# Choosing experts tile by tile while outputs are merged, and ScalarE for the planning's token numbers

## What was changed

- The eleven constants of the planning are loaded by the merging stage's SyncE, in its prologue, into tiles that live through both stages.
- VectorE chooses group and experts in the merging loop, tile by tile (`choose(t - 3)` in slot t, 21 chained instructions of 4 to 32 elements a partition); the last three tiles follow in the epilogue. VectorE's first four slots are unrolled, not two. The order of the comparison and the multiplication by a rank is one instruction now.
- `token_at` is written by ScalarE, one activation for each tile with the token number as its scale, not by GpSimd, one instruction for each batch; TensorE waits for it tile by tile.
- The conversions of `block_expert`, `block_slot`, `expert_end` and `blocks_used` are ScalarE's, between batches; `block_cols` is cleared by GpSimd. The pair weights are computed by VectorE after the first batch's masks, and transposed between the first and the second batch.

```diff
@@ merge_and_route, SyncE prologue
+                for name, tile in plan_consts:
+                    sp.dma_start(tile[:], io[name]).then_inc(plan_in, 16)
@@ merge_and_route, VectorE
+            chain = Chain(dve, choice, 21)
...
+            def choose(t):
+                if fixed(t) and t == 0:
+                    dve.wait_ge(plan_in, 16 * len(plan_consts))
+                chain.tile(t)
+                bank[LOGIT].wait_free(dve, t + 1, 0)
+                at_tile = lambda a: a[:, bass.ds(t, 1), :].rearrange("p a n -> p (a n)")
+                chain(V.tensor_scalar(logit_row[:], at_tile(logits), 1.0, None, ALU.mult))
...
+                def first_max(out, x, largest, ranks, scratch):
+                    chain(V.tensor_reduce(largest, x, AX.X, ALU.max))
+                    chain(V.scalar_tensor_tensor(scratch, x, largest, ranks[:], ALU.is_equal, ALU.mult))
+                    chain(V.tensor_reduce(mv[:], scratch, AX.X, ALU.max))
+                    chain(V.tensor_scalar(out, scratch, mv[:, 0:1], None, ALU.is_equal))
+                first_max(ohg[:], lg, mg[:], rank4, vg[:])
+                chain(V.tensor_scalar(at_tile(route["sh"]), lg, mg[:, 0:1], None, ALU.subtract))
+                chain(V.tensor_tensor(chosen_le[:], le, chosen, ALU.mult))
+                chain(V.tensor_reduce(ein[:], chosen_le[:].rearrange("p g e -> p e g"), AX.X, ALU.add))
+                first_max(oh1[:], ein[:], m1, rank8, v8[:])
+                chain(V.scalar_tensor_tensor(ein[:], oh1[:], -1e30, ein[:], ALU.mult, ALU.add))
+                first_max(oh2[:], ein[:], m2, rank8, v8[:])
+                chain(V.tensor_scalar(at_tile(route["m12"]), m12[:], 1.0, None, ALU.mult))
+                for k, oh in enumerate((oh1, oh2)):
+                    chain(V.tensor_tensor(pair[k], chosen, oh[:].unsqueeze(1).to_broadcast([P, NG, NE_G]), ALU.mult))
+                chain(V.tensor_tensor(at_tile(route["both"]).rearrange("p (g e) -> p g e", g=NG), pair[0], pair[1], ALU.add))
@@ slot, after gelu(t + 2, j) and before the two halves of m_x
+                if has(t - 3):
+                    choose(t - 3)
@@ epilogue
                 for t in range(TILES - 2, TILES):
                     evac_xnT(t)
+                    choose(t - 1)
                     logit(t)
-            run_slots(dve, prologue, slot, epilogue)
+                choose(TILES - 1)
+            run_slots(dve, prologue, slot, epilogue, first=4)
@@ plan_experts, SyncE, GpSimd
-            for dst, src in LOADS:
-                sp.dma_start(dst[:], src).then_inc(consts_in, 16)
...
-            for n, (k, q) in enumerate(BATCHES):
-                pool.wait_ge(block_ready, n + 1)
-                if n >= 2:
-                    pool.wait_ge(placed, n - 1)
-                tiles = token[:, k, q * BATCH:(q + 1) * BATCH]
-                nc.gpsimd.tensor_tensor(token_at[n % 2][:, :, 0:BLOCKS], block_is[n % 2][:],
-                                        tiles.unsqueeze(2).to_broadcast([P, BATCH, BLOCKS]), ALU.mult)\
-                    .then_inc(token_ready, 1)
+            nc.gpsimd.memset(block_cols[:].rearrange("p q c -> p (q c)"), 0).then_inc(cols_set, 1)
@@ plan_experts, ScalarE
+            for n, (k, q) in enumerate(BATCHES):
+                act.wait_ge(block_ready, n + 1)
+                if n >= 2:
+                    act.wait_ge(placed, n - 1)
+                for t in range(BATCH):
+                    nc.scalar.activation(token_at[n % 2][:, t, 0:BLOCKS], block_is[n % 2][:, t, :], ACT.Copy,
+                                         scale=token[:, k, q * BATCH + t:q * BATCH + t + 1]).then_inc(token_ready, 1)
+                if n == 0:
+                    act.wait_ge(block_row_ready, 1)
+                    nc.scalar.activation(block_expert[:], b[5][0:1, 0:BLOCKS], ACT.Copy).then_inc(slots_ready, 1)
+                    for m in range(3):
+                        nc.scalar.activation(block_slot[:, m, :], b[5][0:1, 0:BLOCKS], ACT.Copy, scale=3.0, bias=float(m))\
+                            .then_inc(slots_ready, 1)
+                if n == 1:
...
+                if n == 2:
+                    act.wait_ge(wts_turned, 1)
+                    nc.scalar.activation(wtsT[:], b[6][0:2 * T, 0:P], ACT.Copy).then_inc(wtsT_ready, 1)
@@ plan_experts, TensorE
-            pe.wait_ge(consts_in, 16 * len(LOADS))
-            pe.wait_ge(both_ready, 1)
             pe.wait_ge(ones_ready, 2)
...
                 pe.wait_ge(lane_ready, n + 1)
-                pe.wait_ge(token_ready, n + 1)
                 for t in range(BATCH):
+                    pe.wait_ge(token_ready, n * BATCH + t + 1)
@@ plan_experts, VectorE: the choice for all tiles is left out; pair_weights() moves behind the first masks
+                if n == 0:
+                    pair_weights()
-
-            dve.wait_ge(block_row_ready, 1)
-            chain(V.tensor_copy(brow[:], b[5][0:1, 0:BLOCKS]))
-            chain(V.tensor_copy(block_expert[:], brow[:]))
...
+            dve.wait_ge(slots_ready, 4)
             chain(V.tensor_scalar(block_slot[:], block_slot[:], 3, None, ALU.bitwise_and))
```

More of the change, by code:

```diff
@@ L1272, in _, with merge_and_route @@
                     outputs(e, i)
-def merge_and_route(nc, io, mix_dram, y_dram, x2_dram, xn_dram, logits):
+def merge_and_route(nc, io, mix_dram, y_dram, x2_dram, xn_dram, logits, route, plan_consts):
     semaphores = []
@@ L1333, in merge_and_route @@
         norm_chain = sem("m_norm_chain")
+        vg, v8 = sb("vg", [P, NG]), sb("v8", [P, NE_G])
+        mg, mv, m12 = sb("m_mg", [P, 1]), sb("m_mv", [P, 1]), sb("m_m12", [P, 2])
+        logit_row = sb("logit_row", [P, NG + NE])
+        ohg, oh1, oh2 = sb("ohg", [P, NG]), sb("oh1", [P, NE_G]), sb("oh2", [P, NE_G])
+        chosen_le, ein = sb("chosen_le", [P, NG, NE_G]), sb("ein", [P, NE_G])
+        plan_in, choice = sem("m_plan_in"), sem("m_choice")
         SMALL = [(ident, io["ident"]), (glu_w, io["glu_w"]), (glu_b, io["glu_b"]), (w_r, io["w_r"]), (b_r, io["b_r"]),
@@ L1343, in merge_and_route, with run_slots @@
         has = lambda t: not fixed(t) or 0 <= t < TILES
-        def run_slots(engine, prologue, slot, epilogue, last=2):
+        def run_slots(engine, prologue, slot, epilogue, last=2, first=2):
             prologue()
[L1348 to L1352, removed]
+            for t in range(first):
+                slot(t, t % 2, t // 2)
+            with engine.Fori(0, (TILES - first - last) // 2) as i:
+                slot(i * 2 + first, 0, i + first // 2)
+                slot(i * 2 + (first + 1), 1, i + first // 2)
             for t in range(TILES - last, TILES):
@@ L1400, in epilogue @@
             def epilogue():
+                sp.wait_ge(plan_in, 16 * len(plan_consts))
                 for j in range(2):
@@ L1540, in logit @@
                                 ALU.add).then_inc(bank[LOGIT].free, 1)
+            chain = Chain(dve, choice, 21)
+            rank4, rank8 = (dict(plan_consts)[n] for n in ("rank4", "rank8"))
+            def choose(t):
[5 more added lines that the diff above has]
+                chain(V.tensor_scalar(logit_row[:], at_tile(logits), 1.0, None, ALU.mult))
+                lg, le = logit_row[:, 0:NG], logit_row[:, NG:NG + NE].rearrange("p (g e) -> p g e", g=NG)
+                m1, m2 = m12[:, 0:1], m12[:, 1:2]
+                pair = [route["pair"][k][:, bass.ds(t, 1), :, :].rearrange("p a g e -> p (a g) e") for k in range(2)]
+                chosen = ohg[:].unsqueeze(2).to_broadcast([P, NG, NE_G])
+                def first_max(out, x, largest, ranks, scratch):
[14 more added lines that the diff above has]
+                chain(V.tensor_tensor(at_tile(route["both"]).rearrange("p (g e) -> p g e", g=NG), pair[0], pair[1], ALU.add))
             def slot(t, j, i):
@@ L1676, in _, with plan_experts @@
             run_slots(pe, prologue, slot, epilogue)
-def plan_experts(nc, io, logits, block_cols, block_expert, block_slot, expert_end, blocks_used, x2_dram, wts_dram):
+def plan_experts(nc, io, route, consts, block_cols, block_expert, block_slot, expert_end, blocks_used, x2_dram, wts_dram):
     semaphores = []
@@ L1696, in plan_experts @@
         T = TILES
[L1697 to L1704, removed]
+        named = dict(consts)
+        before, ones, reset, ident, block_no, token, trash, lane_no, column_no = (
+            named[n] for n in ("before", "ones", "reset", "ident", "block_no", "token", "trash", "lane_no", "column_no"))
+        sh, m12, pair = route["sh"], route["m12"], route["pair"]
+        both = route["both"][:].rearrange("p t n -> p (t n)")
         eg, pg = sb("eg", [P, T, NG]), sb("pg", [P, T])
[L1706 to L1709, removed]
         dl, el = sb("p_dl", [P, T]), sb("p_el", [P, T])
-        pair = [sb(f"pair{k}", [P, T, NG, NE_G]) for k in range(2)]
-        both = sb("p_both", [P, T * NE], F32R)
         before_r, ones_r = sb("p_before_r", [P, P], F32R), sb("p_ones_r", [P, P], F32R)
@@ L1721, in plan_experts @@
```

(92 more changed lines are left out.)

## The computation

```python
g_logits = xf @ wg + bg
g_prob = softmax(g_logits);  g_sel = argmax(g_logits);  p_g = g_prob[g_sel]
e_logits = (xf @ we + be).reshape(n, 4, 8)
e_in = e_logits[g_sel]                       # the chosen group's 8 logits
top_v, top_i = top_k(e_in, 2)
w_pair = softmax(top_v) * p_g
expert_id = (g_sel * 8 + top_i).reshape(-1)  # two experts for each token
order = argsort(expert_id)
counts = bincount(expert_id, length=32)
padded = ceil(counts / 128) * 128            # each expert's rows in whole blocks
dest = pad_start[se] + arange(m) - start[se] # row of each (token, expert) pair
pad_tok = full(p_tot, n).at[dest].set(st)    # the token of each row
# then, block by block: y = (silu(xb @ w_gate[e]) * (xb @ w_up[e])) @ w_down[e]
```

## The kernel as it stood

| what | before |
|---|---|
| time, median of 3 runs | 4014.19 us (4013.31 to 4018.18) |
| the profiled execution's own time | 4012.46 us |
| its span in the profile | 4010.7 us |
| TensorE busy, whole span | 3693.2 us (92%) |
| VectorE busy, whole span | 2221.6 us (55%) |
| 1650 to 2100 us (450 us of merging): TensorE, VectorE busy | 448.8, 172.4 us |
| 2130.6 to 2203.8 us (73.2 us, planning): TensorE, VectorE, GpSimd busy | 18.2, 61.5, 19.3 us |
| granted TensorE clock in these two stretches, of full speed | 1.00, 0.50 |

### Its profile

How to read it: one execution, slowest core, us unless ns; L and a number is a source line. 1 busy time by engine, 2 the same in 40 slices (tenths; PEclk the granted TensorE clock), 3 DMA queues, 4 the chain that set the end, 5 groups by cost and what they waited for, 6 DMA issues and landing times. The chain is left out here.

```text
span 4010.7 us, 65353 instructions
## 1 busy us (share of the span) xinstructions
PE 3693.2 (92%) x19155; PEld 3058.0 (76%) x19156; DVE 2221.6 (55%) x4255; ACT 1159.6 (29%) x2505; POOL 1582.9 (39%) x1277
## 2 busy tenths in 40 slices
PE   5999999999999286999993799999999999999998
PEld 4888888888887285788883687878788887888886
DVE  4666565656656775333336745463445556544673
ACT  4333333333333112222220232333233332323232
POOL 1223232322322210000002565676566667666553
PEclk9999999999999597999995899999999999999999
DMA  3000000010000103333330766675556666655664
GB/s 123 32 21 31 21 31 21 31 31 21 31 21 21 54 0 116 117 135 132 126 124 30 263 182 191 192 214 153 178 149 196 183 205 220 202 163 155 184 204 111
DMA packets 174467, 462.98 MB, mean 115 GB/s; under 512 B 17920, under 2 KB 29124, under 8 KB 173896
## 3 DMA queue, kind: packets, MB, share of 16 engines
q1 hardware_dynamic: 144024, 362.77, 26.6%
q0 software_dynamic: 30400, 99.68, 10.4%
HBM read 341.25 MB, written 121.67 MB: 115 GB/s over the span
## 5 line engine op out<-in xcount | busy, mean ns | idle before, releaser
L2080 DVE CAST w_hi<-w_raw 128x2048 fp32r<-128x2048 f32 x192 | 304.4, 1585 | 657.4 <-ACTq L2228 343.0
L2284 PE MATMUL e_bank<-w_hi,e_xT_hi 128*128 x1520 | 615.0, 405 | 41.3 <-issue 20.7
L2285 PE MATMUL e_bank<-w_lo,e_xT_hi 128*128 x1520 | 603.4, 397 | 0.0
L2286 PE MATMUL e_bank<-w_hi,e_xT_lo 128*128 x1520 | 603.3, 397 | 0.0
L754 PE MATMUL a_bank<-a_w_hi,a_xT_hi 128*128 128x512 f32 (+1 forms) x1280 | 497.0, 388 | 36.7 <-DVE a_xT_lo L545 36.7
L2082 DVE TENSOR_TENSOR w_lo<-w_raw,w_hi 128x2048 fp32r<-128x2048 f32 x192 | 506.4, 2638 | 6.6
L756 PE MATMUL a_bank<-a_w_hi,a_xT_lo 128*128 128x512 f32 (+1 forms) x1280 | 482.7, 377 | 0.0
L755 PE MATMUL a_bank<-a_w_lo,a_xT_hi 128*128 128x512 f32 (+1 forms) x1280 | 480.1, 375 | 0.0
L2284 PEld LDWEIGHTS e_bank<-w_hi,e_xT_hi 128*128 128x128 f32 x1520 | 289.0, 190 | 117.5 <-issue 54.9
L2144 POOL DMA_INDIRECT x_dram<-ys,icol x95 | 247.5, 2605 | 264.6 <-ACTq L2231 249.1
L2286 PEld LDWEIGHTS e_bank<-w_hi,e_xT_lo 128*128 128x128 f32 x1520 | 288.4, 190 | 68.1
(11 more groups left out here) (413 smaller groups left out, 6638.3 us busy)
## 6 DMA issues: line engine op xcount, KB each, us to landing
w_raw<-in_w_gate SPq DMA_DIRECT2D x64, 1024.0 KB, 5.5
w_raw<-in_w_up SPq DMA_DIRECT2D x64, 1024.0 KB, 6.2
w_raw<-in_w_down SPq DMA_DIRECT2D x64, 1024.0 KB, 5.7
a_x<-in_x SPq DMA_DIRECT2D x32, 512.0 KB
m_x<-in_x SPq DMA_DIRECT2D x32, 512.0 KB, 4.7
x_dram<-m_x SPq DMA_DIRECT2D x32, 512.0 KB, 2.6
xn_dram<-m_xn SPq DMA_DIRECT2D x32, 512.0 KB, 3.0
w_raw<-x_dram SPq DMA_DIRECT2D x32, 512.0 KB, 5.3
```

The costliest lines, as they stand in the source:

```text
L2080: V.tensor_copy(w_hi[:, part, :], raw[r][:]).then_inc(w_hi_ready, 1)
L2284: nc.tensor.matmul(out[:], lhs_hi[:, k, :], hi, start=k == 0, stop=False)
L2285: nc.tensor.matmul(out[:], lhs_hi[:, k, :], lo, start=False, stop=False)
L2286: ins = nc.tensor.matmul(out[:], lhs_lo[:, k, :], hi, start=False, stop=k == blocks - 1)
```

## A guess before measuring

The bound changes by stage: TensorE in merging, a serial chain of small VectorE operations in planning, where TensorE is nearly idle. Savings of 14.7 and 7.4 us less 1.5 us give some 20.5 us, so 3993.5 us; range 3986 to 4003 us.

## On the chip

Change in run time: -0.66%.

The changed kernel took 3989.15 us (median of 4 runs, 3987.72 to 3994.95), the kernel before 4016.18 us (median of 4, 4013.31 to 4021.72): a ratio of 0.9934, 95% interval 0.9917 to 0.9951, which is 26.5 us (20 to 33) less. Run again on another occasion it took 3994.40 us against 4014.95 us, ratio 0.9943 (0.9927 to 0.9960), 23 us (16 to 29) less. The profiled execution took 3987.72 us, its span is 3985.9 us.

A forecast was written before the change was run, and what follows sets the result against it.

The forecast's parts named there:

- The choice for a tile fits into VectorE's waits in the merging loop: Merging loop: 21 chained VectorE operations take 5.7 us, within 7.5 us of waits a tile; at most 0.1 us delay each.
- The loads, the choice and the counting between the last logits and the count copied out: Boundary from merging to planning: 23.9 us between last logits and first count copied from PSUM become 9.2 us, saving 14.7 us.
- The wait of 0.9 us that was expected behind the last but one choice: Boundary from merging to planning: 0.9 us of waiting, counted within the 9.2 us expected after the last logits.
- The other terms: Same boundary: last tile's choice about 4.4 us, stage change 1.2 us, ScalarE conversions 0.6 us, counting 2.1 us.
- the 3.9 us that were added up: Same boundary, after the last tile's choice: 1.2 us of stage change, 0.6 us of ScalarE conversions, 2.1 us of counting.
- The eight batches of masks and token numbers up to the copy of `p_value`: Planning, first `block_is` to the copy of `p_value`: 29.4 us become 22 us, 7.4 us saved.
- the 22 us that were added up: Planning, to `p_value`: eight batches at about 2.3 us, 1.6 us of small conversions, plus filling and draining.
- A cost of 1.5 us for merging: Merging stage: loss set against the savings; loop delay 0 to 3 us, with 1 us for eleven loads at the start.
- The way to a slower kernel: Merging loop: register arithmetic stretches a choice to 11 us, TensorE waits 1.2 us for 32 tiles, about 4030 us; slower 0.04.

## Review

### Why the prediction was right

Forecast were 3993.5 us (3986 to 4003) and 20.5 us less; measured were 3989.15 us, 26.5 us less (20 to 33), and 23 us less when it was run again.

The main cause of the gain: the planning stage is a serial chain in which TensorE is nearly idle (18.2 of 73.2 us busy before), and the change took 23.7 us out of it. From the last logits to the end of planning the kernel before took 73.4 us and the changed one 49.7 us. Three cuts make it up: loading the eleven constants a stage earlier 7.0 us, choosing tile by tile in the merging loop 8.5 us (each from two kernels that differ in it alone), and ScalarE's token numbers and conversions 8.7 us. They add up to 24.2 us and not 23.7, as the wait for the loads varied by 0.5 us between the traces. At the end of merging the choice gave 1.2 us back, so the stages account for a net gain of 22.5 us, against the 20.5 forecast. That lies inside both measured intervals; the other 4.0 of the 26.5 us are not shown to belong to the change. With loads and choice early and everything else as before, the kernel took 4003.96 us, 13.6 us less than before; with ScalarE's token numbers and conversions alone it took 4005.42 us, 6.8 us less. Together that is 20.4 us; in the planning stage the two halves took off 14.1 and 8.2 us, 22.3 together against 23.7 for both. The 1.4 us between are the 0.5 us of the loads' wait and 0.9 us that the batches took longer with GpSimd once the pair weights had moved behind the first masks.

- The choice for a tile fits into VectorE's waits in the merging loop: right. It took 5.3 us a tile (5.7 assumed from GpSimd's chained pair), the waits for products fell from 7.5 to 2.5 us a tile, and the loop kept its 16.0 us a tile. With 6 more operations a tile the loop still kept it; with 21 more it took 19.0 us and merging 94 us longer. In the loop the choice is free because it ends before a limit, not because it is small.
- The loads, the choice and the counting between the last logits and the count copied out, 23.9 us to 9.2: measured 8.9, so 15.0 us against 14.7. That the total came so near is in part luck, as two errors in its terms cancel. The wait of 0.9 us that was expected behind the last but one choice lies ahead of the last logits and outside this stretch: it showed as an end of merging 1.2 us later than with the choice left in planning. The other terms made 8.3 us and came to 8.9: the last tile's choice took 4.7 us instead of 4.4, the last logits' own 0.2 us were left out, and stage change, conversions and counting took the 3.9 us that were added up.
- The eight batches of masks and token numbers up to the copy of `p_value`, 7.4 us less: mis-sized, 8.7 us measured. From the first mask to the end of the last it took 18.4 us instead of 24.9, and from there to the copy 2.2 us instead of 4.5, as the conversions no longer stand there. No run separates GpSimd's share from that of the conversions. ScalarE's activations follow each other at 0.27 us, 2.1 us a batch instead of the 2.3 assumed, and of the 22 us that were added up 20.7 came.
- A cost of 1.5 us for merging, 1 us of it for the eleven loads at its start: from the first load of the stage to the first product it took 29.8 and 30.2 us with them and 29.4 and 30.1 us without, so no price of the loads shows. In the loop the choice cost nothing either; its price for merging is the 1.2 us at the end.
- The profiled executions of the two kernels lie 24.8 us apart, 1.1 us more than the planning stage explains, and most of that lies in merging, which took 526.1 us before and 524.6 us after. The kernel before ran its second tile in 17.2 us where every other trace has 15.6 us, with TensorE's granted clock at 0.94 of full speed between 1620 and 1650 us against 1.00. Before that the engine had stood idle for most of 45 us in both kernels (9.4 us busy before, 8.9 us after). One trace of the kernel before cannot tell whether that belongs to it; it is counted as none of the change.
- The way to a slower kernel was named with a size too small. The forecast let a choice of 11 us cost 1.2 us a tile, 4030 us. Such a choice (21 more operations, 10.8 us in all) cost 3.0 us a tile and the kernel took 4081 us. What it had missed: in each tile ScalarE first squares the finished `m_x` and only then writes `mT_hi`, before which it had waited for TensorE by just 0.3 us. VectorE's `mT_lo` and TensorE's next product follow, so whatever delays `m_x` by more than 0.3 us lengthens the tile. The room was 5.3 + 2.1 + 0.3 = 7.7 us a tile, not near 10.

The measurement's scatter is as large as the change's smaller half. In the traces the stages ahead of merging, which the change does not touch, ended between 1569.9 and 1582.8 us, and by 7.6 us apart for one and the same kernel; what follows the planning took 1805.6 to 1810.0 us. In the changed kernel, traced twice, the stretches from the first product to the end of planning repeat to 0.1 us, and on them the reading rests.

### What to carry to other kernels

Look for serial work between stages that each need a full engine, and move it tile by tile into the waits of the stage ahead; it is cheaper there even when it takes many more microseconds of its engine (here about 170 us of VectorE time in place of 13.9). Before doing so, find the wait in that slot that is really free: follow the consumers of what will be late, through every engine, add up the waits along each way, and take the smallest sum as the limit (here 2.1 us of VectorE's and 0.3 us of ScalarE's beyond the choice). Work that already lies in the shadow of another engine, such as the pair weights here, gains nothing by being moved, and can be exposed in its new place. When totals scatter by more than the effect, cut the traces at the same events.

### What the runs showed of the hardware

- VectorE's comparison of 128x760 took 0.95 us while GpSimd was idle and 1.96 to 2.20 us when GpSimd's product was running as it began, and then ended 0.80 us after that product; `lane_is`, 128x1024, kept its 1.21 us beside a product that started after it. By the Trainium skill, "GPSIMD Engine Reference", section Key points, GpSimd shares its SBUF interfaces with VectorE, with contention for VectorE instructions with two SBUF inputs. `block_is`, with its doubled time, agrees; `lane_is` has two such inputs as well and kept its time. Whether that is because it had started before GpSimd's product, no run here separates.
- A choice for all tiles at once took 13.9 us, tile by tile 32 times 5.3 us, some 170 us: an operation on 4 to 32 elements still takes 0.16 to 0.23 us, one on 256 elements 0.42 us. The Trainium skill, "VectorE: DVE Perf Modes", in its section on the TRN2 errata, states that many small tiles pay a fixed latency each; the trace agrees. With the choice back in planning the kernel took 7.9 us more, so here the latency was worth paying.
- ScalarE's conversions of 128x95 are each 0.358 us long and start 0.27 us apart: the rate, not the length, sets the batch.
- With 21 more operations a tile TensorE waited 2.99 us and its granted clock then fell from 1.00 to 0.50 of full speed (2.4 to 1.2 GHz; 1934 to 1936 us); after a wait of 2.91 us in the tile before it stayed at 1.00. At the lower clock its 128x512 matmuls started 0.43 us apart, at the full one 0.23 us.
